# Score levels of a gated linear recurrence taken in pairs, with products of 192 columns

## The edit

The levels are taken in pairs (2 and 4, 8 and 16, 32 and 64 tokens), each pair in two halves of four chunks. A block of four quarters of u tokens (u = 1, 4, 16) is multiplied at once: besides the queries Q there is a second copy QX whose queries reach one or two quarters further back, and one product of each chunk's keys takes 96 columns from Q and 96 from QX. VectorE copies the scores of a half out under masks in three operations in place of one per level, and forms QX for the next pair as it scales queries and keys on. The last level multiplies 64 keys with 64 queries and is copied without a mask. k_tok now lies in the memory of QX. The products of a half wait for the masked copies of the half before and, from the second pair on, for the spread of two halves before. The definitions of the new masks (built once at the start on GpSimd) and of two semaphores are left out here.

```diff
@@ -327,7 +330,11 @@
         xs = part("x_stage", [P, NB, D])
         xss = part("x_stage_sample", [DEC, D])
         w[0] = arena
-        Q = [part(f"hg_q{s}", [P, T]) for s in range(2)]
+        q_at = w[0]
+        QQ = part("hg_q", [P, 3, T])
+        Q = [QQ[:, 0, :], QQ[:, 2, :]]
+        QX = QQ[:, 1, :]
+        HKT = at("k_tok", [P, NB, P], F32, q_at + T * 4)
         K = [part(f"hg_k{s}", [P, T]) for s in range(2)]
         G = [part(f"hg_gate{s}", [P, T]) for s in range(2)]
         F = part("hg_f", [P, T])
...
@@ -909,16 +918,28 @@
 
             def hg_level(h, l):
 
-                half = LEVELS[l] // 2
-                if l:
-                    pe.wait_ge(hg_spread_done, h * NL + l)
+                if l == 6:
+                    hg_top(h)
+                    return
+                u, c0 = 4 ** (l // 2), l % 2 * 4
+                if l > 1:
+                    pe.wait_ge(hg_spread_done, h * NL + l - 1)
                 else:
-                    pe.wait_ge(hg_qp_ready, h + 1)
-                pe.wait_ge(hg_s_ready, h * (NL + 1) + max(l, 1))
-                q = Q[h % 2][:, 0:SEQ].rearrange("p (c n u m) -> p c n u m", c=NB, u=2, m=half)
+                    pe.wait_ge(hg_qp_ready, 2 * h + l + 1)
+                pe.wait_ge(hg_s_ready, h * (NL + 1) + l + 1)
+                for c in range(c0, c0 + 4):
+                    q = QQ[:, h % 2:h % 2 + 2, c * P:(c + 1) * P].rearrange("p x (n m) -> p x n m", m=4 * u)[:, :, :, u:]
+                    at = 256 * (c % 2)
+                    last = pe.matmul(PS[:, 3 + c // 2 % 2, at:at + 192], K[h % 2][:, c * P:(c + 1) * P], q, start=True, stop=True)
+                last.then_inc(hg_p_full, 1)
+
+            def hg_top(h):
+
+                pe.wait_ge(hg_spread_done, h * NL + 6)
+                pe.wait_ge(hg_s_ready, h * (NL + 1) + 7)
                 for c in range(NB):
-                    last = pe.matmul(PS[:, 3 + l % 2, c * 64:(c + 1) * 64], K[h % 2][:, c * P:(c + 1) * P], q[:, c, :, 1, :],
-                                     start=True, stop=True)
+                    last = pe.matmul(PS[0:64, 3, c * 64:(c + 1) * 64], K[h % 2][:, c * P:c * P + 64],
+                                     Q[h % 2][:, c * P + 64:(c + 1) * P], start=True, stop=True)
                 last.then_inc(hg_p_full, 1)
 
             def hg_spread_v(h):
@@ -1979,10 +2000,6 @@
                 v.scalar_tensor_tensor(out=O[:], in0=O[:], scalar=vec(G_GN)[:, h:h + 1], in1=RS[:],
                                        op0=ALU.mult, op1=ALU.mult).then_inc(hg_on, 1)
 
-            def hg_pairs(ap, l):
-
-                return ap.rearrange("p (n u m) -> p n u m", u=2, m=LEVELS[l] // 2)
-
             def hg_totals(h, l):
 
                 fine = TOT[l] if l else F
@@ -1993,26 +2010,107 @@
                     dve.wait_ge(hg_state_ready, h * NB)
                 v.tensor_tensor(TOT[l + 1][:], pair[:, :, 0], pair[:, :, 1], ALU.mult).then_inc(hg_tot, 1)
 
+            moved = [0]
+
+            def move(ins):
+
+                moved[0] += 1
+                ins.then_inc(hg_moved, 1)
+
+            def halves(x, half, u):
+
+                return x[:, half * 512:half * 512 + 512].rearrange("p (n s m) -> p n s m", s=4, m=u)
+
+            def block_totals(r, half):
+
+                n = SEQ >> (2 * r + 1)
+                tot = (TOT[2 * r] if r else F)[:, half * n:half * n + n]
+                return tot.rearrange("p (n s) -> p n s", s=4)
+
+            def hg_reach(h, r, half):
+
+                u = 4 ** r
+                n = P // u
+                q, x, tot = halves(Q[h % 2], half, u), halves(QX, half, u), block_totals(r, half)
+                dve.wait_ge(hg_tot, h * NL + 2 * r)
+                dve.wait_ge(hg_moved, moved[0])
+                move(v.tensor_tensor(x[:, :, 2:0:-1, :], q[:, :, 2:4, :], tot[:, :, 1:3].unsqueeze(3).to_broadcast([P, n, 2, u]),
+                                     ALU.mult))
+                dve.wait_ge(hg_moved, moved[0])
+                return v.tensor_tensor(x[:, :, 3, :], x[:, :, 1, :], tot[:, :, 1:2].to_broadcast([P, n, u]), ALU.mult)
+
+            def hg_first(h, half):
+
+                cols = slice(half * 512, half * 512 + 512)
+                move(v.tensor_tensor(Q[h % 2][:, cols], Q[h % 2][:, cols], F[:, cols], ALU.mult))
+                hg_reach(h, 0, half).then_inc(hg_qp_ready, 1)
+
             def hg_spread(h, l):
 
-                half, n = LEVELS[l] // 2, SEQ // LEVELS[l]
-                fine = TOT[l] if l else F
-                tot = fine[:, 0:2 * n].rearrange("p (n u) -> p n u", u=2)
-                q, k = hg_pairs(Q[h % 2][:, 0:SEQ], l)[:, :, 1, :], hg_pairs(K[h % 2][:, 0:SEQ], l)[:, :, 0, :]
+                r, half = l // 2, l % 2
+                u = 4 ** r
+                n = P // u
+                q, x, k = halves(Q[h % 2], half, u), halves(QX, half, u), halves(K[h % 2], half, u)
+                tot = block_totals(r, half)
+                pair = TOT[2 * r + 1][:, half * 2 * n:(half + 1) * 2 * n].rearrange("p (n s) -> p n s", s=2)
                 dve.wait_ge(hg_p_full, h * NL + l + 1)
-                dve.wait_ge(hg_qp_ready, h + 1)
-                dve.wait_ge(hg_spread_done, h * NL + l)
-                v.tensor_tensor(q, q, tot[:, :, 0:1].to_broadcast([P, n, half]), ALU.mult)
-                v.tensor_tensor(k, k, tot[:, :, 1:2].to_broadcast([P, n, half]), ALU.mult).then_inc(hg_spread_done, 1)
+                dve.wait_ge(hg_qp_ready, 2 * h + half + 1)
+                dve.wait_ge(hg_spread_done, h * NL + max(0, l - 1))
+                dve.wait_ge(hg_tot, h * NL + 2 * r + 1)
+                move(v.tensor_tensor(k[:, :, 0:4:2, :], k[:, :, 0:4:2, :], tot[:, :, 1:4:2].unsqueeze(3).to_broadcast([P, n, 2, u]), ALU.mult))
+                after = moved[0]
+                move(v.tensor_tensor(q[:, :, 1, :], q[:, :, 1, :], tot[:, :, 0:1].to_broadcast([P, n, u]), ALU.mult))
+                move(v.tensor_tensor(q[:, :, 2:4, :].rearrange("p n s m -> p n (s m)"), x[:, :, 2:4, :].rearrange("p n s m -> p n (s m)"),
+                                     tot[:, :, 0:1].to_broadcast([P, n, 2 * u]), ALU.mult))
+                dve.wait_ge(hg_moved, after)
+                both = k[:, :, 0:2, :].rearrange("p n s m -> p n (s m)")
+                last = v.tensor_tensor(both, both, pair[:, :, 1:2].to_broadcast([P, n, 2 * u]), ALU.mult)
+                if r + 1 < NR:
+                    move(last)
+                    last = hg_reach(h, r + 1, half)
+                last.then_inc(hg_spread_done, 1)
+
+            def hg_spread_top(h):
+
+                q, k = (x[:, 0:SEQ].rearrange("p (n u m) -> p n u m", u=2, m=64) for x in (Q[h % 2], K[h % 2]))
+                tot = TOT[6][:].rearrange("p (n u) -> p n u", u=2)
+                dve.wait_ge(hg_p_full, (h + 1) * NL)
+                dve.wait_ge(hg_spread_done, h * NL + 6)
+                dve.wait_ge(hg_tot, h * NL + 6)
+                v.tensor_tensor(q[:, :, 1, :], q[:, :, 1, :], tot[:, :, 0:1].to_broadcast([P, NB, 64]), ALU.mult)
+                v.tensor_tensor(k[:, :, 0, :], k[:, :, 0, :], tot[:, :, 1:2].to_broadcast([P, NB, 64]),
+                                ALU.mult).then_inc(hg_spread_done, 1)
+
+            taken = [0]
 
             def hg_take(h, l):
 
-                s = hg_pairs(SA[:], l)[:, :, 1, :].rearrange("p (c n) m -> p c n m", c=NB)
-                m = lmask[l][:].bitcast(U16).rearrange("p (n m) -> p n m", m=LEVELS[l] // 2).unsqueeze(1)
+                r, c0 = l // 2, l % 2 * 4
+                u = 4 ** r
+                n = 32 // u
+                sa = SA[:, c0 * P:(c0 + 4) * P].rearrange("p (c n m) -> p c n m", c=4, m=4 * u)
+                ps = PS[:, 3:5, :].rearrange("p b (c x) -> p (b c) x", x=256)
+                near, far = ps[:, :, h % 2 * 96:h % 2 * 96 + 96], ps[:, :, 96 - h % 2 * 96:192 - h % 2 * 96]
+                near, far = (x.rearrange("p c (n m) -> p c n m", m=3 * u) for x in (near, far))
+                nm = near_mask[r][:].bitcast(U16).rearrange("p (n m) -> p n m", m=3 * u)
+                fm = far_mask[r][:].bitcast(U16).rearrange("p (n m) -> p n m", m=2 * u)
+                dve.wait_ge(hg_p_full, h * NL + l + 1)
                 dve.wait_ge(hg_s_ready, h * (NL + 1) + l + 1)
-                v.copy_predicated(s, m.to_broadcast([P, NB, P // LEVELS[l], LEVELS[l] // 2]),
-                                  PS[:, 3 + l % 2, :].rearrange("p (c n m) -> p c n m", c=NB, m=LEVELS[l] // 2)
-                                  ).then_inc(hg_s_ready, 1)
+                v.copy_predicated(sa[:, :, :, u:], nm.unsqueeze(1).to_broadcast([P, 4, n, 3 * u]), near).then_inc(hg_taken, 1)
+                dve.wait_ge(hg_taken, taken[0] + 1)
+                v.copy_predicated(sa[:, :, :, 2 * u:], fm.unsqueeze(1).to_broadcast([P, 4, n, 2 * u]), far[:, :, :, u:]).then_inc(hg_taken, 1)
+                dve.wait_ge(hg_taken, taken[0] + 2)
+                v.copy_predicated(sa[:, :, :, 3 * u:], nm[:, :, u:2 * u].unsqueeze(1).to_broadcast([P, 4, n, u]),
```

(53 more changed lines are left out.)

## The computation

```python
def step(state, inp):                      # one chunk of tokens
    qc, kc, vc, lc = inp
    b = jnp.cumsum(lc, axis=1)             # lc: log of the forget gate
    diff = b[:, :, None] - b[:, None, :]
    decay = jnp.exp(jnp.where(mask, diff, -jnp.inf))
    scores = jnp.einsum('bthk,bshk,btshk->bhts', qc, kc, decay)
    o = (jnp.einsum('bhts,bshv->bthv', scores, vc)
         + jnp.einsum('bthk,bhkv->bthv', qc * jnp.exp(b), state))
    b_last = b[:, -1]
    new_state = (jnp.exp(b_last)[..., None] * state
                 + jnp.einsum('bshk,bshv->bhkv', kc * jnp.exp(b_last[:, None] - b), vc))
    return new_state, o
...
xn = rmsnorm(x, norm_mix[l])
q, f, i, g = jnp.split(xn @ w_in, 4, axis=-1)     # fg from f; kh = 1 - fg; vh = i
o, s_new = hgrn_chunked(qh, kh, vh, logf)
o = rmsnorm(o, gnorm) * jax.nn.silu(g)
x = x + o @ w_out
```

## Baseline

| what | value |
|---|---|
| median of 3 timed runs | 2844.78 us (2844.46 to 2847.6) |
| span of the profiled execution | 2841.7 us |
| TensorE busy (PE) | 2769.9 us, 97% |
| VectorE busy (DVE) | 1232.8 us, 43% |
| GpSimd busy (POOL) | 1102.5 us, 39% |
| share of PE in the chain that ended last | 91% |
| level products (L920) | 896 records, 107.2 us busy |
| mean granted TensorE clock | 0.990 |

### Its profile

How to read it: one execution, slowest core, us unless ns; L and a number is a source line. 1 busy time by engine, 2 the same in 40 slices (tenths; PEclk the granted TensorE clock), 3 DMA queues, 4 the chain that set the end, 5 groups by cost and what they waited for, 6 DMA issues and landing times.

```text
span 2841.7 us, 43485 instructions
## 1 busy us (share of the span) xinstructions
PE 2769.9 (97%) x17625; PEld 2687.1 (95%) x17625; DVE 1232.8 (43%) x2152; ACT 574.3 (20%) x1182; POOL 1102.5 (39%) x962
## 2 busy tenths in 40 slices
PE   7999999989999999999999999988999999999999
PEld 6999999989999999999999888876899999999999
DVE  4344444454433333333361345677433333333335
ACT  4222222222300000000020233354130000000003
POOL 5333333333433344433336324303443333444434
PEclk9999999999999999999999999999999999999999
DMA  3211111121111111111122111164311111111111
GB/s 105 60 54 54 52 51 50 43 98 56 45 46 45 45 45 45 45 50 55 45 90 68 43 54 51 43 208 156 119 45 54 52 45 45 45 45 45 46 59 61
DMA packets 202241, 175.06 MB, mean 62 GB/s; under 512 B 6290, under 2 KB 185093, under 8 KB 202062
## 3 DMA queue, kind: packets, MB, share of 16 engines
q1 hardware_dynamic: 162592, 141.67, 16.0%
q10 hardware_dynamic: 39470, 30.78, 3.4%
HBM read 147.06 MB, written 25.36 MB: 61 GB/s over the span
## 4 chain that ended last, share of the span: by engine, by line
PE 91%; DVE 5%; ACT 1%; issue 1%; POOL 1%; DMA 0%; SPq 0%; PEld 0%; ACTq 0%; DVEq 0%; PEldq 0%; POOLq 0%
PE ps L727 27%; PE ps L729 26%; PE ps L728 26%; PE ps L920 3%; PE ps L1160 2%; PE ps L1180 1%; DVE act_lo L1941 1%; DVE stats L2206 1%; PE ps L1268 1%; PE ps L906 1%; PE ps L953 1%; PE ps L962 1%; PE ps L886 0%; PE ps L946 0%; DVE probs L2200 0%
## 5 line engine op out<-in xcount | busy, mean ns | idle before, releaser
L727 PE MATMUL ps<-act_hi,w_hi 128*128 128x344 f32 (+2 forms) x3808 | 1243.2, 326 | 27.2 <-DVE act_lo L1913 7.7
L728 PE MATMUL ps<-act_lo,w_hi 128*128 128x344 f32 (+2 forms) x3808 | 1220.8, 321 | 0.0
L729 PE MATMUL ps<-act_hi,w_lo 128*128 128x344 f32 (+2 forms) x3808 | 1220.8, 321 | 0.0
L676 POOL TENSOR_TENSOR w_hi<-w_stage,ones 128x512 fp32r<-128x512 f32 (+1 forms) x412 | 429.2, 1072 | 1308.4 <-PEq L777 1152.2
L727 PEld LDWEIGHTS ps<-act_hi,w_hi 128*128 128x128 f32 x3808 | 718.8, 189 | 43.6 <-issue 32.0
L728 PEld LDWEIGHTS ps<-act_lo,w_hi 128*128 128x128 f32 x3808 | 718.7, 189 | 3.5 <-issue 1.7
L729 PEld LDWEIGHTS ps<-act_hi,w_lo 128*128 128x128 f32 x3808 | 718.7, 189 | 0.0
L680 POOL TENSOR_TENSOR w_lo<-w_stage,w_hi 128x512 fp32r<-128x512 f32 (+1 forms) x412 | 539.4, 1341 | 8.1
L727 PE MATMUL ps<-h_hi,w_hi 128*128 128x344 f32 x1056 | 339.4, 321 | 1.1 <-DVE resid L2121 1.1
L729 PE MATMUL ps<-h_hi,w_lo 128*128 128x344 f32 x1056 | 337.2, 319 | 0.0
L728 PE MATMUL ps<-h_lo,w_hi 128*128 128x344 f32 x1056 | 337.0, 319 | 0.0
(11 more groups left out here) (295 smaller groups left out, 2227.3 us busy)
## 6 DMA issues: line engine op xcount, KB each, us to landing
w_stage<-in_w_gate_up SPq DMA_DIRECT2D x88, 512.0 KB, 4.7
w_stage<-in_w_down SPq DMA_DIRECT2D x44, 512.0 KB, 3.9
w_stage<-in_w_in_a SPq DMA_DIRECT2D x32, 512.0 KB, 5.2
w_stage<-in_w_kv SPq DMA_DIRECT2D x16, 512.0 KB, 4.2
v_page<-in_cache_v SPq DMA_DIRECT2D x16, 512.0 KB, 7.1
w_stage<-in_w_out_b SPq DMA_DIRECT2D x12, 512.0 KB, 4.5
k_page<-in_cache_k SPq DMA_DIRECT2D x10, 512.0 KB, 5.4
x_spill<-resid ACTq DMA_DIRECT2D x8, 516.0 KB, 3.0
```

Of the source, the lines that this page charges most:

```text
L676: last = g.tensor_tensor(hi[:, part], WST[:, part], ones[:, 0:1].to_broadcast([P, quarter]), ALU.mult)
L727: pe.matmul(out, wh, xh, start=first, stop=False)
L728: pe.matmul(out, wh, xl, start=False, stop=False)
L729: return pe.matmul(out, wl, xh, start=False, stop=last)
```

## Timing with the edit

The edit cost 0.8% of the run time.

The changed kernel takes 2865.76 us (median of 4 runs, 2864.94 to 2869.38), beside 2844.62 us for the kernel before in the same runs: a ratio of 1.008, 95% interval 1.0068 to 1.0093. It is 21 us slower. Its profiled execution has a span of 2864.6 us, 22.9 us more than the span before.

The account below looks back on a forecast made before the run. TensorE was taken to set the time in the mixer's eight heads: 24 us saved, less 7 us of waits in seven heads and 5 in the last, nets 12 us. Forecast 2832 us, range 2817 to 2846.

Parts of the forecast that it names:

- The saving on TensorE: Level products in the eight mixer heads: shorter products save 3.0 us a head, 24 us in eight, all on the path.
- level products now have a level of slack: Mixer levels: slack before products need scaled queries hides most added VectorE work, leaving about 1 us waiting in seven heads each.
- VectorE's added work: Mixer heads: 67 operations instead of 30 and about 3,100 more elements a partition, priced at 8.8 us a head.
- The rival: Mixer heads: added VectorE work costs 1.57 times as much, TensorE waits some 5 us each, about 2862 us; slower: chance 0.13.
- The last head: Last of eight mixer heads: 4 to 6 us of waiting, since little other work lies between levels.

## Afterwards

### Why the prediction was wrong

The prediction forecast 2832 us, 13 us faster, by saving 24 us on TensorE and losing about 12 us in waits. The kernel became 21 us slower.

**The main cause.** In each of the first seven heads the last level needs the spread (the scaling of queries and keys) of the half whose products come just before it; a half is four chunks of a pair of levels. On TensorE a single part of the next head's input projection, 3.75 us, lies between them. In five of these heads VectorE needed 6.8 us from the end of those products to the end of that spread: 3.2 us to finish work that came before, 1.3 us for the masked copies, 2.4 us for the spread. Most of this lies beside GpSimd's split of the next weight slab, where operations on two SBUF tensors take 1.0 to 1.5 us, from 8 to 256 elements alike. TensorE stood still for 3.1 us there, and for 19.5 us before the last level in all seven. Behind five of these waits the granted clock fell to 0.50 (1.2 GHz) for about 3.5 us, 1.5 us each. With one more projection part moved ahead of the last level, and nothing else changed, these waits were gone and the kernel took 2838.53 us. With that split cut to an eighth in six heads, the last half's copies and spread took 2.6 us there, VectorE had nothing left to finish before them, and the kernel took 2840.47 us. The first takes back 27 us, the second 25 us.

- **The saving on TensorE was right.** The step priced the 48 records of 192 columns at 8.4 us and the last level at 1.9 us, 3.0 us saved a head. Measured: 8.9 and 1.1 us instead of 13.3, 3.3 us a head; over the kernel 107.2 us became 81.2. That the sum came so close is partly luck: the wide products were priced 0.5 us too low and the last level 0.8 us too high.
- **The step that failed: "level products now have a level of slack".** From it the prediction concluded that most of VectorE's added work hides, and allowed 1 us of waiting a head. The slack holds for the halves, which need the spread of two halves before. The last level does not have it: as before the change, it needs the spread that comes just before it. Before, that spread ended 3.3 us after the products and only 0.4 us before TensorE came to the last level (0.8 us in the seventh head). The trace of before held that number; the prediction went by VectorE's idle time summed over the head, 11.6 us. Now the spread ends 6.8 us after the products. The last level alone waited 2.8 us a head in the mean, and one half some 1.4 us more.
- **VectorE's added work was taken too small.** The step priced 37 operations and 3,100 elements at 8.8 us a head from undisturbed rows; one head's VectorE time went from 33.74 to 46.04 us, 12.3 us more. Over eight heads the copies of the levels' scores went from 49.6 to 83.3 us, and the scalings of queries and keys, with the second copy of the queries, from 130.5 to 208.7 us. One reason is that the copies of the first pair (u = 1) took 0.74 us each, with 384, 256 or 128 elements alike. Such backlog made the wait of 1.5 us before the fourth half: with the queries that reach further back left out the waits before the halves fell from 10.9 to 0.8 us and the kernel took 2853.86 us, with the copies of the far scores left out they vanished and it took 2847.59 us. With both left out it took 2839.35 us, 26 us less than the changed kernel. So the added work has a large price of its own, but most of it lies elsewhere than before the last level: 14.9 of the 19.5 us of waits there stayed, while VectorE was waiting for products.
- **The rival came near in time (2862 us), not in mechanism.** It let all added VectorE work cost 1.57 times as much beside GpSimd, from a mean of 1086 against 693 ns for operations of 512 elements. That mean mixes three undisturbed operations of 0.69 us with three beside a split of 1.35 to 1.55 us. The trace shows another rule: masked copies out of PSUM keep their 0.3 to 0.6 us, while nearly every operation with two SBUF inputs takes about as long as one of the split's operations (1.15 and 1.35 us in the mean), be it 8, 128 or 256 elements. So a chain of four short operations took 5.6 us there, measured where neither reaching queries nor far copies were formed; before the change the same place had two operations of 512 elements, of 1.5 and 1.8 us. The Trainium skill says in "SBUF — State Buffer", under "Who interferes with whom", that a VectorE instruction with two SBUF inputs contends with a GpSimd instruction that reads SBUF, and under "SBUF: two separate sides" that the shared port pair is held for the whole instruction. The durations here agree: 1.25 us for 8 elements beside the split, 0.28 us for 128 without it.
- **The clock was not in the sum.** The chip granted 1.00 all through the first seven heads of before, where TensorE never stood still. Behind five of the seven waits before the last level (2.8 to 3.1 us) it granted 0.50, and records started 285 ns apart instead of 156; behind another wait of 3.11 us it stayed at 1.00, so the length of the wait alone does not tell. With 18 products that nothing reads laid into the wait, the clock stayed at 1.00 and the heads took 73.4 instead of 74.9 us, but the time, 2863.05 us, was not clearly lower, since the clock then stayed low for longer in the last head. So the price of 1.5 us is read from the rows; its share of the time was not shown by that run.
- **The last head** was forecast at 4 to 6 us of added waiting. TensorE's idle time in it grew by 7.7 us, from 9.7 to 17.4 us; it came out 4.0 us longer, with the saving on its products already in it.

What stays open: the 10.9 us before the halves were not taken away in any run that kept all of VectorE's operations, and the 1.5 us before the first head were not followed up. Even with the projection part moved, the kernel was only 5 us faster than the kernel before (2838.53 against 2843.66 us in the same runs), not by the 26 us by which its level products became shorter. No run changed VectorE's own order: the copies (1.3 us) and a gate product of 8 elements (1.25 us) now stand ahead of the last half's spread, where before the change both came behind it.

### What to carry to other kernels

When one engine's work is hidden behind another's, look for each wait at how much work lies between the step that opens the chain and the step that needs its end; the mean idle time of the hidden engine does not tell it, and one stage can have much less lead than the others, as the last level did here with 0.4 us. Price VectorE operations by what runs beside them: next to GpSimd's split, four operations of 128 and 256 elements on SBUF tensors took 5.6 us, two of 512 elements 3.3 us. A wait of 3 us on TensorE can cost more than its length, here 1.5 us more, because the clock that follows may be slower.

### What the hardware showed that was not expected

Beside GpSimd's split a VectorE operation of 8 elements took 1.25 us and one of 256 took 1.50 us, while masked copies from PSUM of 384 elements beside the same split took 0.58 us, and 0.60 us without it. Masked copies in runs of one to three elements took 0.74 us for 128, 256 and 384 elements; in runs of 4 elements and more they took 0.30, 0.44 and 0.58 us. And 16 records with 64 keys and 64 columns took 1.1 us, 72 ns each, where those with 128 keys and 64 columns took 119 ns before the change; their weight loads took 138 instead of 192 ns in the mean.
